# Hybrid decoder block on eight cores: the first pieces of x over two other queues, two more groups of tile 0 ahead of its norm, a later load of tile 2's rows, and other figures in the planner

**Trace summary.** How to read it: one execution, slowest core, us unless ns; L and a number is a source line. 1 busy time by engine, 2 the same in 40 slices (tenths; PEclk the granted TensorE clock), 3 DMA queues, 4 the chain that set the end, 5 groups by cost and what they waited for, 6 DMA issues and landing times.

```text
span 1380.6 us, 25650 instructions; the slowest of 8 cores (1371.8 to 1380.6 us)
## 1 busy us (share of the span) xinstructions
PE 1341.2 (97%) x7106; PEld 643.6 (47%) x7106; DVE 1059.2 (77%) x1934; ACT 923.6 (67%) x1651; POOL 437.7 (32%) x757
## 2 busy tenths in 40 slices
PE   5998999999999999999999999999999999999998
PEld 2444444544444444444444444444444544444443
DVE  4777998787878776797757977778887787787465
ACT  3777878766677666777646776666767666667652
POOL 3434555444444443332223331123221212111120
PEclk9999999999999999999999999999999999999999
DMA  8999889999999999998999969796577766664361
GB/s 151 173 198 195 137 145 193 171 199 191 190 204 184 211 182 207 208 209 215 232 202 212 266 175 254 172 247 179 154 207 184 191 194 196 160 187 128 111 226 62
DMA packets 151274, 258.78 MB, mean 187 GB/s; under 512 B 44000, under 2 KB 44128, under 8 KB 150240
## 3 DMA queue, kind: packets, MB, share of 16 engines
q0 software_dynamic: 46368, 89.94, 43.3%
q1 hardware_dynamic: 74016, 158.81, 37.9%
q10 hardware_dynamic: 30752, 8.40, 4.0%
HBM read 301.91 MB, written 37.75 MB: 246 GB/s over the span
## 4 chain that ended last, share of the span: by engine, by line
PE 90%; DMA 4%; ACT 2%; DVE 2%; issue 1%; ACTq 0%; POOL 0%; DVEq 0%; POOLq 0%
PE PS L643 68%; PE PS L651 14%; DMA WS<-wpk 2%; DMA KTT<-KT 1%; PE PS L857 1%; PE PS L694 1%; PE PS L691 1%; PE PS L855 1%; PE PS L840 1%; PE PS L822 1%; DMA GB<-xt 1%; PE PS L566 1%; PE PS L815 1%; PE PS L875 0%; PE PS L601 0%
## 5 line engine op out<-in xcount | busy, mean ns | idle before, releaser
L643 PE MATMUL PS<-HT,WS 128*128 128x512 bf16 x3584 | 833.4, 380 | 9.6 <-ACT QT L735 3.3
L643 PEld LDWEIGHTS PS<-HT,WS 128*128 128x128 bf16 x3584 | 346.8, 98 | 400.7 <-issue 22.3
L633 POOL DMA_DIRECT2D WS<-wpk x305 | 168.2, 555 | 374.8 <-PE PS L643 244.7
L680 DVE SCALAR_TENSOR_TENSOR XC<-XA,PAR,XC 128x512 f32<-128x512 f32 x192 | 142.2, 743 | 1.6
L540 POOL TENSOR_SCALAR SMALL<-SMALL 128x4 f32<-128x4 f32 (+1 forms) x101 | 35.7, 353 | 312.9 <-DVE SMALL L862 226.3
L643 PE MATMUL PS<-SGB,WS 128*128 128x512 bf16 x512 | 117.2, 379 | 0.0
L541 POOL TENSOR_TENSOR SMALL<-SMALL,NHALF 128x4 f32<-128x4 f32 (+1 forms) x101 | 109.9, 1089 | 13.1 <-POOL SMALL L540 0.9
L643 PE MATMUL PS<-SG,WS 128*128 128x512 bf16 x512 | 113.9, 379 | 0.0
L845 ACT ACTIVATE SBF<-ST,G 128x128 bf16<-128x128 f32 x192 | 76.1, 396 | 25.8 <-DVE ST L849 19.8
L823 DVE TENSOR_TENSOR ATT<-PS,MSK 128x512 bf16<-128x512 f32 x64 | 43.1, 687 | 65.4 <-PE PS L822 60.5
L752 DVE TENSOR_TENSOR_SCAN BB<-KEEP,BB 128x512 f32<-128x512 bf16 x64 | 76.7, 1212 | 2.8 <-ACT BB L751 2.7
(11 more groups left out here) (143 smaller groups left out, 2258.3 us busy)
## 6 DMA issues: line engine op xcount, KB each, us to landing
WS<-wbf SPq DMA_DIRECT2D x335, 256.0 KB, 4.3
WS<-wpk POOLq DMA_DIRECT2D x305, 256.0 KB, 11.1
XR<-x SPq DMA_DIRECT2D x58, 512.0 KB, 9.3
wbf<-WS SPq DMA_DIRECT2D x80, 256.0 KB, 8.6
y<-XR SPq DMA_DIRECT2D x30, 512.0 KB, 5.7
HT<-xt POOLq DMA_DIRECT2D x7, 1024.0 KB, 13.0
WR<-wpk POOLq DMA_DIRECT2D x8, 256.0 KB, 20.2
HT<-x SPq DMA_DIRECT2D x2, 512.0 KB, 4.4
```

The lines of the kernel that those rows point to most:

```text
L633: P.emit("pool", lambda e: e.dma_start(out=W.phys[:, :], in_=dram["wpk"][k]), [], [W], dma_sem=s_ws[1], cost=560.0, nbytes=1 << 19, after= ...
L643: P.emit("pe", lambda e, k=k: e.matmul(ps.f32, W.phys[:, k * 128:(k + 1) * 128], src(k), start=(k == 0), stop=(k == 7)), [W] + src_bufs(k) ...
L680: dve(lambda e, k=k: e.scalar_tensor_tensor(C[:, :], X[:, k:k + TT], par(P_CW + 8 * k + m), C[:, :], ALU.mult, ALU.add), [bX, bC, b_PAR], ...
```

**Starting point.**

- median of three runs: 1381.93 us (1379.62 to 1382.4)
- the profiled execution, its own time: 1382.19 us
- its span (core 5, the slowest): 1380.6 us
- spans of the eight cores: 1371.8 to 1380.6 us
- granted TensorE clock, mean of a core: 0.996 to 0.999
- TensorE matmul busy: 1341.2 us, 97%
- VectorE, ScalarE, GpSimd busy: 1059.2, 923.6, 437.7 us
- chain that ended last, by engine: PE 90%, DMA 4%, ACT 2%, DVE 2%

**Reference program.**

```python
h = rms_norm(x, norm_g[l])
z = h @ w_in[l]                                  # (B,S,8192): xa, ga, q, f, i, gb, gm
xa = causal_depthwise_conv(xa, conv_w[l], conv_b[l])
ya = rg_lru(xa, ...) * jax.nn.silu(ga)           # branch A
out_a = ya @ proj_a[l]
f = lb + (1.0 - lb) * jax.nn.sigmoid(f_pre)
o = hgrn2_chunked(silu(q), 1.0 - f, i_in, log(f))# branch B, chunk by chunk with a carried state
yb = rms_norm(o, hg_norm_g[l]) * jax.nn.silu(gb)
out_b = yb @ proj_b[l]
g_a, g_b = jnp.split(jax.nn.sigmoid(gm + b_merge[l]), 2, axis=-1)
x = x + (g_a * out_a + g_b * out_b) @ w_out[l]
return rms_norm(x, final_norm_g)
```

**Patch.** Tile 0: pieces 1 and 3 of x are issued on the GpSimd queue instead of ScalarE's (0 and 2 stay on SP's); the planner is told when each of the four pieces lands (`fix`). The first loads of weights no longer wait for piece 0. The groups q 0 and f 0 also take the unnormalised chunks, and VectorE multiplies their results by RB when it copies them out of PSUM.

Tile 2: the loads of its x rows wait for the last dense matmul recorded before 3.2 on the scale of the recording order. For tiles 4 and 5 the planner takes an x load 6 us longer than before.

Transposes by DMA: the planner takes 300 KB for 200 KB, and for those of O 3000 ns of extra latency for 1500. The planner's DMA starts at 4.2 us for 0. In the last tile two of the output groups of the tile before are recorded one phase earlier (`EARLY`).

The diff, without the lines that carry `fix` through `Op` and `emit`:

```diff
--- before.py
+++ after.py
@@ -21,15 +21,22 @@
 XLAT = 8000.0
+XLT = 6
+X2_AT = 3.2
 DT = 4
+DTK = 4
+CONST_AT = 0.17
+OLAT = 3000.0
+EARLY = 2
 GATES0 = (4, 4, 4, 4)
...
 LAST_PE = 4
-RAWQ = [(0, 4), (0, 6)]
-RAWF = [(0, m) for m in range(4, 8)]
+FIRST_RAW = [(0, 0)]
+RAWQ = FIRST_RAW + [(0, 4), (0, 6)]
+RAWF = FIRST_RAW + [(0, m) for m in range(4, 8)]
 FIRST_GATES = [("gma", 0, e) for e in range(8)] + [("gmb", 0, e) for e in range(8)]
...
@@ -235,7 +244,7 @@
         table = 0
-        dma_free = 0.0
+        dma_free = 4200.0
         q_free = {"sp": 0.0, "act": 0.0}
@@ -318,6 +327,8 @@
                     op.end = dma_free + self.DMA_LAT + op.lat
+                if op.fix:
+                    op.end = op.fix
             else:
@@ -543,7 +554,7 @@
             T, b, i = r_XR.take()
-            P.emit("sp", lambda e: e.dma_start(out=T[:, :], in_=xv[tile, j]), writes=[b], dma_sem=s_xr[i], cost=450.0, nbytes=1 << 19, after=after, lat=XLAT if tile < 4 else 2000.0)
+            P.emit("sp", lambda e: e.dma_start(out=T[:, :], in_=xv[tile, j]), writes=[b], dma_sem=s_xr[i], cost=450.0, nbytes=1 << 19, after=after, lat=XLAT if tile < XLT else 2000.0)
             return T, b, i
@@ -558,8 +569,8 @@
                 T4.append((T, b))
-                XF.append(P.emit(("sp", "act")[g % 2], lambda e, g=g, T=T: e.dma_start(out=T.rearrange("p (c t) -> p c t", c=2), in_=dram["xt"][0, :, 2 * g:2 * g + 2, :]),
-                                 writes=b, dma_sem=s_xf[g], cost=450.0, nbytes=1 << 19, bias=FB))
+                XF.append(P.emit(("sp", "pool")[g % 2], lambda e, g=g, T=T: e.dma_start(out=T.rearrange("p (c t) -> p c t", c=2), in_=dram["xt"][0, :, 2 * g:2 * g + 2, :]),
+                                 writes=b, dma_sem=s_xf[g], cost=450.0, nbytes=1 << 19, bias=FB, fix=(7500.0, 10700.0, 10900.0, 13000.0)[g]))
             ps = Bank("b")
@@ -587,7 +598,7 @@
         def ht_make(tile):
-            after = [P.chains["dense"]] if tile == 1 else ()
+            after = [P.chains["dense"]] if tile == 1 else live["hold2"] if tile == 2 else ()
             pt = Bank("b")
@@ -616,7 +627,7 @@
                 return kept[k]
-            hold = () if tile else XF[0:1] if not nload else groups[-LOOK:][:1] if len(groups) >= LOOK else ()
+            hold = () if tile else groups[-LOOK:][:1] if len(groups) >= LOOK else ()
             nload[k] = 1
@@ -718,28 +729,30 @@
 
-        def raw_copy(T, ps, b):
-            if RAWE == "dve":
+        def raw_copy(T, ps, b, scaled):
+            if scaled:
+                dve(lambda e: e.tensor_tensor(T[:, :], ps.f32, RB[:, :], ALU.mult), [ps, b_RB], [b], 615.0)
+            elif RAWE == "dve":
                 dve(lambda e: e.tensor_copy(T[:, :], ps.f32), [ps], [b], 615.0)
...
         def q_group(tile, m):
-            ps = group_fm("q", m, tile, *hsrc(tile))
+            ps = group_fm("q", m, tile, *hsrc(1 if (tile, m) in FIRST_RAW else tile))
             Q, bQ, _ = r_QT.take()
...
                 B, bB, _ = live["bb", tile, m] = r_BB.take()
-                raw_copy(B, ps, bB)
+                raw_copy(B, ps, bB, (tile, m) in FIRST_RAW)
                 act(lambda e: e.activation(Q[:, :], B[:, :], AF.Silu), [bB], [bQ], 490.0, T_SILU)
...
         def f_group(tile, m):
-            ps = group_fm("f", m, tile, *hsrc(tile))
+            ps = group_fm("f", m, tile, *hsrc(1 if (tile, m) in FIRST_RAW else tile))
             S, bS, _ = r_SS.take()
             if (tile, m) in RAWF:
-                raw_copy(S, ps, bS)
+                raw_copy(S, ps, bS, (tile, m) in FIRST_RAW)
                 act(lambda e: e.activation(S[:, :], S[:, :], AF.Tanh, scale=-0.5), [bS], [bS], 490.0, T_SILU)
@@ -801,22 +814,22 @@
 
-        def by_dma(tile, m):
-            return tile >= DT and not (tile == NTILES - 1 and m >= 8 - LAST_PE)
+        def by_dma(tile, m, d):
+            return tile >= d and not (tile == NTILES - 1 and m >= 8 - LAST_PE)
 
...
             T, bT, _ = r_ATT.take()
-            if not by_dma(tile, m):
+            if not by_dma(tile, m, DTK):
                 p1 = Bank("s")
...
                 P.emit("act", lambda e: e.dma_start(out=L[:, :, :], in_=K[:, :], transpose=True), [bK], [bL],
-                       dma_sem=s_kt[i], cost=1250.0, nbytes=200000, lat=1500.0, bias=AB)
+                       dma_sem=s_kt[i], cost=1250.0, nbytes=300000, lat=1500.0, bias=AB)
             pa = Bank("s")
@@ -869,7 +882,7 @@
             z = tile % 2
-            if not by_dma(tile, m):
+            if not by_dma(tile, m, DT):
                 p2 = Bank("s")
@@ -878,7 +891,7 @@
                 P.emit("act", lambda e: e.dma_start(out=V[:, :, :], in_=O[:, :, :].rearrange("p h v -> p (h v)"), transpose=True), [bO], [bV],
-                       dma_sem=s_ot[i], cost=1250.0, nbytes=200000, lat=1500.0, bias=AB)
+                       dma_sem=s_ot[i], cost=1250.0, nbytes=300000, lat=OLAT, bias=AB)
                 dve(lambda e: e.scalar_tensor_tensor(SGB[z][:, m, :], V[:, :, :].rearrange("p h v -> p (h v)"), par(P_HG), SGB[z][:, m, :], ALU.mult, ALU.mult),
@@ -994,7 +1007,8 @@
         at(-0.31, setup_late)
-        at(0.17, setup_consts)
+        at(CONST_AT, setup_consts)
+        at(X2_AT, lambda: live.update(hold2=[P.chains["dense"]]))
         at(FNG_AT, lambda: P.emit("sp", lambda e: e.dma_start(out=FNG[:, :], in_=dram["fng"]), writes=[b_FNG], dma_sem=s_c[1], cost=450.0, nbytes=1 << 19,
@@ -1029,7 +1043,7 @@
                 N += [(pb_group, t - 1, e) for e in range(4)]
-            early = 0 if t == NTILES - 1 else 4
+            early = EARLY if t == NTILES - 1 else 4
             if ph == 2 and before:
...
             if ph == 3 and before:
```

More of the change, by code:

```diff
@@ L107 @@
     __slots__ = ("eng", "fn", "deps", "order", "succ", "dma_sem", "nbytes", "sig", "need_sig", "cost", "table",
-                 "key", "npred", "ready", "end", "seq", "bias", "banks", "chain", "takes", "lat")
+                 "key", "npred", "ready", "end", "seq", "bias", "banks", "chain", "takes", "lat", "fix")
     def __init__(self, eng, fn, dma_sem, cost, table, nbytes, bias, seq):
@@ L131, in __init__ @@
         self.lat = 0.0
+        self.fix = 0.0
 class Prog:
@@ L149, in __init__, with emit @@
         self.chains = {}
-    def emit(self, eng, fn, reads=(), writes=(), dma_sem=None, cost=100.0, table=0, nbytes=0, bias=0.0, chain=None, after=(), lat=0.0):
+    def emit(self, eng, fn, reads=(), writes=(), dma_sem=None, cost=100.0, table=0, nbytes=0, bias=0.0, chain=None, after=(), lat=0.0, fix=0.0):
         op = Op(eng, fn, dma_sem, cost, table, nbytes, bias, len(self.all))
         op.lat = lat
+        op.fix = fix
         deps = {}
```

**Predicted.** The prediction took TensorE, busy through 97% of the span, as the bound, so only its gaps could be won. It summed 1381.9 - 5.5 (start) - 2.0 (waits) + 1.5 (weights) = 1375.9 and predicted 1376 us, between 1370.5 and 1381.5.

**Outcome.** The kernel now needs 0.6% more time.

The changed kernel is slower: it took 1385.8 to 1391.8 us, 1388.7 in the mean, beside 1380.5 us of the kernel before in the same series; the ratio is 1.006, with a 95% interval of 1.0046 to 1.0073.

What follows compares the result with a forecast made beforehand.

Steps and rivals of the forecast that it cites:

- Late data, the rival: Follow-up experiments' rival: the earlier start shifts DMA traffic, so data land late whatever was planned; 1386 us or more, no chance given.
- half of 4.6 us of waits: TensorE's waits for weights (2.6 us) and one DMA transpose (2.0 us): slack and held rows may remove half, counted as 2.0 us.
- gain or lose 2 us: Allowance for the new order of all engines' work: 2 us either way, not in the sum.
- The named waits: TensorE's waits of 2.6 us for weights and 2.0 us for one transpose by DMA, of which half might go.
- The prediction's strongest way to the other side: Unheld weights delay pieces of x some 3 us, reordered VectorE and ScalarE add 2 us waits: 1386 us; slower had chance 0.10.
- The start: TensorE's widest gap, before steady work at 29.06 us: 5.5 us gained, from earlier ones matmuls and four unnormalised groups.
- the earlier matmuls with ones: At the start, piece 0 landing first brings the ones matmuls forward by 3.5 us, if the last piece keeps up.
- the groups: At the start, four unnormalised groups of 32 matmuls instead of two cover the stretch before steady work: 2.0 us more.
- The 1.5 us taken off for weights: After 20 us the DMA engines are full, so an earlier TensorE meets weights hardly earlier: 1.5 us lost.
- the sum of the prediction: Whole kernel: 1381.9 us less 5.5 for the start and 2.0 for waits, plus 1.5 for weights, giving 1375.9 us.

**Why the prediction was wrong.**

**The main cause.** The change is slower because of a figure in its planner: loads of x of tiles 4 and 5 are planned 6 us longer, and together with 300 KB instead of 200 for a transpose this gives an order in which TensorE waits for the norm of tile 5 and for a head's keys between 740 and 790 us. With both figures put back and all the rest of the change kept, the kernel took 1374.54 us, 0.9954 of the kernel before (0.9938 to 0.9970); with the latency alone put back, 1374.94 us. The two figures in the kernel before, without the rest, made 1397 us of 1381. Late data, the rival, are excluded twice: with the earlier start, the unheld weights and the held rows in place there is no such loss (one core of eight lost 6 us to a late row), and in the changed kernel the last row of x of tile 5 had landed some 16 to 18 us before ScalarE squared it, on all eight cores.

**The step that failed.** The prediction took the planning figures for slack that can only help, half of 4.6 us of waits, and let the new order "gain or lose 2 us". The named waits, 2.6 us for weights and 2.0 for a transpose, did go: neither is among TensorE's waits on the slowest core of the changed kernel (the transpose was never the kernel's wait, but that of one core of eight). But the order cost some 14 us in the median of the cores, seven times the allowance. The four small matmuls that spread the norm of tile 5, which stood behind 3011 to 3016 dense ones (those of the groups of eight), came to stand behind 2984 and 2992, while the square of the last row of x that they hang on came no earlier, 745.2 us for 744.9; before, they ran 2.3 us after their operand was made, and afterwards TensorE waited 1.9 us for it. Three score matmuls (queries by keys) moved from behind the 3196th dense matmul to behind the 3086th, while their keys were made at 780.3 us for 779.2, and TensorE waited 3.7 us. The prediction's strongest way to the other side, 1386 us, is near the measured time, but half of its reason did not come: the pieces of x were to land some 3 us later, and the last of them landed at 13.2 us for 13.3 (issue and time to landing on the slowest cores). Its other half, waits elsewhere of some 2 us, lacked the second price of a wait, the clock: over 60 us the waits on the slowest core were 5.7 us more than before, and the half clock behind them took another 5.2.

The Trainium skill ("TensorE: Matmul & The Clock Gate", part 1) says that the clock has a half and a full level and that idling brings the half one. The trace agrees: 1.00 in the kernel before and 0.83 in the changed one from 775 to 795 us, after a wait of 3.7 us. The same page (part 1) puts the penalty at half of the throttled time, which is the reckoning used here, from the granted clock.

**What was right.** The start gave 4.7 us in the median of the cores at 44 us, for 5.5 forecast: piece 0 lands first, the matmuls with ones start at 9.6 us for 14.5, and the four unnormalised groups cover the making of the normalised chunks without a gap. Of its two terms the earlier matmuls with ones, put at 3.5 us, gave 2.1 at the first dense matmul, as they waited another 1.5 us for the sum of a later piece; the groups, put at 2.0 us, gave 2.4 more up to the 25th. The 1.5 us taken off for weights were mis-sized: TensorE gave back 3 us near 45 us, waiting 1.5 to 2.3 for a cast of VectorE and on three cores up to 0.7 for resident weights, with the clock at half afterwards on seven of eight cores; 2 came back by 140 us, where the kernel before waited 2.6 us for weights. Without the two figures the sum of the prediction, 1375.9 us, would have met the 1374.5 measured, in part by luck: the lead in the middle of the span was 3.7 us, and the rest stood only in the last tile, where a run without the early output groups came out the same in total. That sum also takes 2.0 us for half of 4.6, which is 2.3.

**What to carry to other kernels.**

Where a planner orders in-order engines, a figure of its model is an edit of the program: making it more cautious does not add slack everywhere, it moves the places of operations that hang on it, and one of them can land in front of the busiest engine. Before such a figure is counted as harmless, compare the two orders on that engine and ask of each operation that moved forward whether its operand is there; price a wait there with the slower clock behind it, and change figures of the plan and work at the start in separate runs. That an operand's transfer has landed is not enough: here the row was in place, and the operation on another engine that makes the operand from it stood late in that engine's order.

**What was not expected of the hardware.**

The half clock cost about as much as the waits that brought it (5.2 and 5.7 us): on seven of the eight cores of the changed kernel's profile the clock was at half for 10 us or more between 740 and 790 us, and on none in the kernel before. And the median x load took 9.3 us from issue to landing before and 9.4 after, for 5.7 us in the old plan (2 + 2 us of latency and 512 KB at 308 bytes per ns) and 11.7 in the new one: the new figure is no further from these medians than the old one, and its order is the slower.
